# Hybrid RG-LRU and gated-delta step on eight cores: finer first transfers, eight input buffers, squares summed three tiles behind

## The chip, the cores and the metric

One Trainium2 chip. The kernel runs the same program on its 8 cores, each on its own data, with nothing exchanged between them. The metric is the device time of the slowest core in microseconds (us), the median of several executions. Engines are named as the profile names them: PE is TensorE (PEld its weight loads), DVE VectorE, ACT ScalarE, POOL GpSimd, SP SyncE, which here only issues transfers.

## The reference, cut to what matters

One layer of a decoder trunk over 1024 prompt positions and 8 sequences of 8 new positions. The layer's middle (convolutions, RG-LRU scan, chunked gated delta rule) is left out here. What the change touches is the very start: the RMS norm of the input and the product with the combined input projection.

```python
def rmsnorm(x, w):
    xf = x.astype(jnp.float32)
    y = xf * lax.rsqrt(jnp.mean(xf * xf, axis=-1, keepdims=True) + EPS)
    return (y * w.astype(jnp.float32)).astype(x.dtype)
...
        hn = rmsnorm(x, norm1[l])
        proj = hn @ w_in[l]
        xr, yr, qkv_raw, z, rest = jnp.split(proj, SPLITS[:4], axis=-1)
        ...
        x = x + jnp.concatenate([out_rg, out_gdn], axis=-1) @ w_out[l]
        hf = rmsnorm(x, norm2[l])
        x = x + (jax.nn.silu(hf @ w_gate[l]) * (hf @ w_up[l])) @ w_down[l]
```

All of it is float32.

## The kernel before, in words

Each core holds the input transposed: features on the 128 partitions, KT = 8 tiles of 128 features, T = 1032 columns (up to 1024 prompt positions and one sequence of 8). A column is scaled by norm1 before the product and by the root mean square only after it, so the product can begin before the sum of squares is known.

A product of float32 values is made of three products of parts: a value is split into a rounded high part (`ht[:, 0]`, `w_hi`) and the rest (`ht[:, 1]`, `w_lo`), and `mm3` adds hi·hi, hi·lo and lo·hi into one bank of PSUM (lines 124, 125 and 126). A weight unit is one column tile of `w_in`, 128 x 8 x 128 values, 512 KB. `w_raw`, `w_hi` and `w_lo` of it stand in a ring of NA = 4.

The first two weight units, 0 and 1 (two key heads), are multiplied together, feature tile by feature tile, in the order in which the input comes. For feature tile `f` PE waits for the high part (`ht_hi_done`) and the low part (`ht_lo_done`), and then does 18 products: 2 units, 3 column groups of 344, 3 products of parts. All eight tiles make 144. For one feature tile ACT makes the high part (`ht<-xs,norms`, line 1023), DVE the low part (line 1369), and POOL a scaled copy of the core's own last columns (`xq`, line 1811). For the sum of squares ACT squares the tile (line 1015, into `sqsum` for tile 0 and into one of 2 buffers `sqx` for the others) and DVE adds it to `sqsum` (line 1365), one tile behind its low part. `square(f)` waits from `f` = 3 on until the buffer's last square has been added.

The weights of units 0 and 1 are split in two pieces: feature rows 0 and 1 (128 KB a unit), and rows 2 to 7 (384 KB). ACT rounds a piece (`first_high`, line 1009) and DVE makes its rest (`first_low`, line 1357). These stand in ACT's and DVE's instruction order behind tiles 0 and 1.

SP issues in this order: norms, x tile 0, first pieces of units 0 and 1, x tile 1, second pieces, x tiles 2 and 3, two constants (`expo`, `cst`), x tiles 4 to 7, unit 2, nine small inputs, unit 3 and so on. The input stands in NX = 4 buffers `xs`, so x tile 4 waits until tile 0 has been used by ACT, DVE and POOL, and likewise 5, 6 and 7.

After the 144 products PE waits for the finished `sqsum`:

```python
            eng.wait_ge(first_in, NFIRST)
            eng.wait_ge(sqsum_done, KT - 1)
            for m in range(MT):
                mm = eng.matmul(psum[0:rows_of(m), 6, m:m + 1], sqsum[:, toks(m)], ones[:, 0:1], start=True, stop=True)
```

That is line 610, 18 short products (9, each of two passes) that sum over the features. Behind them stands the projection of the gates (lines 601 to 604, `gw`; its low part is made by DVE behind the last addition and behind the low part of unit 2), then the turning of the root mean squares to rows (lines 622 and 626), unit 2, the turning of the gates (line 634), and the rest: ten more large units with the convolutions and recurrences beside them, small units for the core's own 128 + 8 positions, the chunked delta rule, output projection and the feed-forward part (lines 971 and 988).

The buffers `xs`, `sqx` and `sqsum` lie where later tensors (`uu`, `rb_*`, and after the change also `vv` and `kk`) will stand.

## Time and profile before

| what | us |
|---|---|
| median of 3 executions | 450.77 |
| their lowest and highest | 449.22 and 501.68 |
| the profiled execution | 450.31 |
| its span, slowest core (core 3) | 448.5 |
| spans of the eight cores | 444.6 to 448.5 |
| PE busy on core 3 | 419.2 (93%) |
| DVE, ACT, POOL busy | 235.7, 176.6, 78.0 |

The profiled execution's own time is 450.31 us, and the span from the first to the last instruction of its slowest core is 448.5 us: 1.8 us lie around the span. Times in rows count from the span's start on that core. In a row of the timeline the first number is the start, the second the length; a PE product's length includes its way through the array, so the rate of products is read from start to start. "[5.96 <-DMA xs]" says how long the engine had been idle and what ended it.

### The profile page before, as it was taken

Reading aid. Unit: us, or ns where it says so; the run is one execution under the profiler, and the core shown is the slowest. Engines: PE = TensorE matmul, PEld = TensorE weight load, DVE = VectorE, ACT = ScalarE, POOL = GpSimd, SP = SyncE. Lnnn points to the kernel's source line nnn. Section 1 sums busy time; section 2 is a strip of 40 time slices with the busy share of each in tenths; the row PEclk is TensorE's granted clock in tenths of the full one; section 3 lists DMA queues with packets and bytes.
Section 4 is the critical chain, followed back from the end, with each engine's and each line's share of the span. In section 5 each row is a group of like instructions: output and inputs, shape, how many; then the busy total and the mean of one; then the engine's idle time right before and its main releaser. Section 6 shows DMA issues by size and latency. Waiting matters only on the chain.

```text
span 448.5 us, 7927 instructions; the slowest of 8 cores (444.6 to 448.5 us)
## 1 busy us (share of the span) xinstructions
PE 419.2 (93%) x3160; PEld 397.7 (89%) x3160; DVE 235.7 (53%) x459; ACT 176.6 (39%) x396; POOL 78.0 (17%) x129
## 2 busy tenths in 40 slices
PE   0999999999999999999989979799999999999993
PEld 0998898879998999999878868789999999999993
DVE  1891597427895789997887545754211111110002
ACT  4961576478315812723544586323200000011110
POOL 1323029000110430014264232320000000000000
PEclk9999989999999999999999989899999999999998
DMA  7852010100120242238703960469989888800001
GB/s 201 264 195 95 0 50 0 48 31 18 51 68 6 67 143 94 94 82 250 258 0 130 289 200 1 189 233 316 312 326 285 274 299 292 248 1 0 1 1 50
DMA packets 29252, 61.23 MB, mean 137 GB/s; under 512 B 12448, under 2 KB 14752, under 8 KB 29216
## 3 DMA queue, kind: packets, MB, share of 16 engines
q1 hardware_dynamic: 29216, 60.73, 42.2%
q8 instruction: 25, 0.41, 0.4%
q14 instruction: 11, 0.09, 0.1%
HBM read 58.53 MB, written 2.19 MB: 135 GB/s over the span
## 4 chain that ended last, share of the span: by engine, by line
PE 83%; DVE 8%; ACT 3%; issue 3%; DMA 2%; POOLq 0%; POOL 0%; DVEq 0%; SPq 0%; ACTq 0%
PE psum L971 18%; PE psum L124 9%; PE psum L988 9%; PE psum L125 9%; PE psum L126 9%; PE psum L742 4%; PE psum L701 3%; PE psum L879 3%; PE psum L800 2%; PE psum L788 2%; PE psum L748 2%; DMA xs<-in_x_t 2%; PE psum L674 2%; PE psum L773 2%; PE psum L686 1%
## 5 line engine op out<-in xcount | busy, mean ns | idle before, releaser
L124 PE MATMUL psum<-ht,w_hi 128*128 128x344 f32 x288 | 101.8, 354 | 11.4 <-DVE w_lo L1357 11.4
L125 PE MATMUL psum<-ht,w_hi 128*128 128x344 f32 x288 | 93.4, 324 | 0.0
L126 PE MATMUL psum<-ht,w_lo 128*128 128x344 f32 x288 | 93.4, 324 | 0.0
L971 PE MATMUL psum<-hfs,plain 128*128 128x136 f32 x704 | 81.9, 279 | 0.0
L971 PEld LDWEIGHTS psum<-hfs,plain 128*128 128x128 f32 x704 | 81.7, 190 | 0.0
L124 PEld LDWEIGHTS psum<-ht,w_hi 128*128 128x128 f32 x288 | 55.5, 193 | 14.9 <-issue 13.3
L125 PEld LDWEIGHTS psum<-ht,w_hi 128*128 128x128 f32 x288 | 55.5, 193 | 3.1 <-issue 1.9
L126 PEld LDWEIGHTS psum<-ht,w_lo 128*128 128x128 f32 x288 | 55.4, 192 | 0.0
L1778 DVE TENSOR_TENSOR gu<-psum,rs_own 128x272 f32<-128x272 f32 x22 | 9.7, 441 | 63.4 <-PE psum L971 63.4
L988 PE MATMUL psum<-hh,plain 128*128 128x136 f32 x352 | 42.1, 279 | 0.0
L988 PEld LDWEIGHTS psum<-hh,plain 128*128 128x128 f32 x352 | 41.4, 190 | 0.0
L1334 ACT ACTIVATE sg<-gu 128x136 f32<-128x136 f32 x22 | 7.0, 317 | 71.8 <-DVE gu L1778 71.8
L1754 DVE TENSOR_TENSOR xo<-xo,psum 128x136 f32<-128x136 f32 x16 | 4.7, 295 | 47.1 <-PE psum L988 39.2
L742 PE MATMUL psum<-xq,plain 128*128 128x140 f32 x192 | 24.4, 284 | 0.0
L742 PEld LDWEIGHTS psum<-xq,plain 128*128 128x128 f32 x192 | 23.4, 190 | 0.0
L1405 DVE SCALAR_TENSOR_TENSOR rb_xc<-raw,conv_w,rb_xc 128x1035 f32<-128x1035 f32 x12 | 17.4, 1450 | 5.3 <-ACT rb_xc L1055 5.2
L1405 DVE SCALAR_TENSOR_TENSOR kk<-raw,conv_w,kk 128x1035 f32<-128x1035 f32 x12 | 15.6, 1297 | 7.4 <-ACT kk L1058 7.2
L1830 POOL COPY states<-raw 128x3 f32<-128x3 f32 x12 | 4.3, 359 | 84.8 <-DVE raw L1396 84.8
L446 POOL TENSOR_TENSOR uu<-cst,d_all 128x512 f32<-128x512 f32 x8 | 10.3, 1292 | 45.4 <-PE psum L773 45.4
L788 PEld LDWEIGHTS psum<-uu,mp 128*96 128x96 f32 (+2 forms) x192 | 13.5, 141 | 5.0 <-issue 1.9
L788 PE MATMUL psum<-uu,mp 128*96 128x96 f32 (+2 forms) x192 | 16.0, 228 | 1.9 <-DVE uu L1589 1.5
L701 PE MATMUL psum<-rb_xc,rg_w 128*128 128x346 f32 (+1 forms) x48 | 17.0, 457 | 0.0
(244 smaller groups left out, 684.6 us busy)
## 6 DMA issues: line engine op xcount, KB each, us to landing
plain<-in_w SPq DMA_DIRECT2D x86, 512.0 KB, 5.8
w_raw<-in_w SPq DMA_DIRECT2D x10, 512.0 KB, 3.7
xs<-in_x_t SPq DMA_DIRECT2D x8, 516.0 KB, 7.2
w_raw<-in_w SPq DMA_DIRECT2D x2, 384.0 KB, 8.7
xo<-in_x_t SPq DMA_DIRECT2D x1, 544.0 KB, 8.4
out_y<-hf SPq DMA_DIRECT2D x2, 272.0 KB, 2.7
rg_w<-in_rg_w SPq DMA_DIRECT2D x1, 512.0 KB, 5.8
scratch_a<-uu SPq DMA_DIRECT2D x32, 16.0 KB
```

Of the source, the lines that this page charges most:

```text
L124: pe.matmul(out, w_hi, x_hi, start=start, stop=False)
L125: pe.matmul(out, w_hi, x_lo, start=False, stop=False)
L126: return pe.matmul(out, w_lo, x_hi, start=False, stop=stop)
L446: return eng.tensor_tensor(by_block(out), by_block(over(diag, P)), compact[:, t - 1, :, :].unsqueeze(2).to_broadcast([P, H, NB, BL]), ALU. ...
L701: eng.matmul(psum[:, gate_bank(j, n, q), 0:m], rg_w[:, j, q, :], rb_xc[:, a:a + m], start=True, stop=True).then_inc(gate_mm, 1)
L742: mm = eng.matmul(small_bank(u), plain[home(u)][:, f, :], xq[:, f, :], start=f == 0, stop=f == KT - 1)
L788: mm = eng.matmul(psum[0:n, 3, h * P + first:(h + 1) * P], mp[:, h, 0:n], inverse(t)[:, h, first:], start=True, stop=True)
L879: mm = eng.matmul(bank(b, P, NO), plain[home(u)][:, f, :], mixs[f], start=f == 0, stop=f == KT - 1)
L971: mm = eng.matmul(bank(2 * (f % 2) + q, P, NO), plain[home(u)][:, d, :], hfs[:, d, :], start=d == 0, stop=d == KT - 1)
L988: mm = eng.matmul(bank(4 + d % 2, P, NO), plain[home(u)][:, n % KT, :], hh[:, f, :], start=f == 0, stop=f == FT - 1)
L1405: eng.scalar_tensor_tensor(out=dst, in0=raw[u % 2][:, q:q + WC], scalar=taps(u, q), in1=dst, op0=ALU.mult, op1=ALU.add).then_inc(conv, 1)
L1778: eng.tensor_tensor(gu[b][:, :, :], psum[:, 2 * b:2 * b + 2, 0:NO], rs_own[:, :].unsqueeze(1).to_broadcast([P, 2, NO]), ALU.mult).then_inc ...
```

## The change

- Weights of units 0 and 1 come in three pieces: row 0, rows 1 to 3, rows 4 to 7 (`FIRST_ROWS = (0, 1, 4, KT)`), two transfers a piece, one for each unit. The last and largest piece stands behind x tile 3.
- x tile 0 comes in three transfers, one for each column group. Norms are issued by ACT instead of SP. `expo` and `cst` stand behind x tile 5.
- For feature tiles 0 and 1 (`PIECES = 2`) ACT and DVE make high and low parts by column group, and PE goes through group by group with both units.
- Eight buffers `xs`: no x tile waits for a buffer.
- Four buffers `sqx` (`NQX`). ACT's squares of tiles 0, 1 and 2 stand later, and from tile 4 on a square stands behind the next tile's high part. DVE adds square `f - 3` behind the low part of tile `f`, and the last three after the loop.

Line numbers below the touched places move, so line 610 and its like have other numbers in the changed kernel. The diff, cut to its core:

```diff
-NA, NX = 4, 4
-FIRST_ROWS = 2
+NA = 4
+FIRST_ROWS = (0, 1, 4, KT)
+PIECES = 2
+NQX = 4
...
+    E = Plan(nc, kv_at)
+    xs = [E(f"xs{s}", [P, T]) for s in range(KT // 2)]
     E = Plan(nc, early_at)
-    xs = [E(f"xs{s}", [P, T]) for s in range(NX)]
-    sqx = [E(f"sqx{s}", [P, T]) for s in range(2)]
+    xs += [E(f"xs{s}", [P, T]) for s in range(KT // 2, KT)]
+    F = Plan(nc, (kv_at + 4 * H * WC + 31) // 32 * 32)
+    sqx = [F(f"sqx{s}", [P, T]) for s in range(NQX)]
...
@@ SP @@
             def load_xs(f):
-                if f >= NX:
-                    eng.wait_ge(ht_lo_done, f - NX + 1)
-                    eng.wait_ge(xq_done, f - NX + 1)
-                    eng.wait_ge(sqx_done, f - NX + 1)
-                eng.dma_start(xs[f % NX][:, :], i["x_t"][f]).then_inc(xs_in[f % NX], 16)
+                eng.dma_start(xs[f][:, :], i["x_t"][f]).then_inc(xs_in[f], 16)
...
-            eng.dma_start(norms[:, :, :], i["norms"]).then_inc(norms_in, 16)
-            load_xs(0)
-            for u in range(2):
-                load_first(u, slice(0, FIRST_ROWS), first_w[u])
+            for n, (a, m) in enumerate(GROUPS):
+                eng.dma_start(xs[0][:, a:a + m], i["x_t"][0][:, a:a + m]).then_inc(xs_in[0] if n else norms_in, 16)
+                if n == 0:
+                    load_first(0)
             load_xs(1)
-            for u in range(2):
-                load_first(u, slice(FIRST_ROWS, KT), w_in[u])
+            load_first(1)
             load_xs(2)
             load_xs(3)
-            for dst, src in first_consts:
-                eng.dma_start(dst, src).then_inc(first_in, 16)
+            load_first(2)
             for f in range(4, KT):
                 load_xs(f)
+                if f == 5:
+                    for dst, src in first_consts:
+                        eng.dma_start(dst, src).then_inc(first_in, 16)
...
@@ PE @@
             for f in range(KT):
...
+                if f < PIECES:
                     for n in range(3):
-                        contract(u, n, f)
+                        eng.wait_ge(ht_hi_done, 3 * f + n + 1)
+                        eng.wait_ge(ht_lo_done, 3 * f + n + 1)
+                        for u in range(2):
+                            if n == 0:
+                                eng.wait_ge(first_hi, 2 * f + u + 1)
+                                eng.wait_ge(first_lo, 2 * f + u + 1)
+                            contract(u, n, f)
...
@@ ACT @@
             def square(f):
 
-                if f >= 3:
-                    eng.wait_ge(sqsum_done, f - 2)
-                eng.activation((sqx[f % 2] if f else sqsum)[:, :], xs[f % NX][:, :], ACT.Square).then_inc(sqx_done, 1)
+                if f >= NQX:
+                    eng.wait_ge(sqsum_done, f - NQX)
+                eng.activation((sqx[f % NQX] if f else sqsum)[:, :], xs[f][:, :], ACT.Square).then_inc(sqx_done, 1)
...
@@ DVE @@
-                if f >= 2:
-                    add_squares(f - 1)
+            for f in range(PIECES, KT):
+                eng.wait_ge(ht_hi_done, 2 * PIECES + f + 1)
+                low_input(f, 0, T)
+                if f == 3:
+                    first_low(2)
+                elif f > 3:
+                    add_squares(f - 3)
+            for f in range(KT - 3, KT - 1):
+                add_squares(f)
             add_squares(KT - 1)
```

On ACT, from the start of the program to the high part of x tile 4, before (`xs` numbers are buffers: the second `xs0` is tile 4):

```order
L1023 ACTIVATE ht_116<-xs0_117,norms_51 128x1032 [waits xs_in0,norms_in]
L1009 ACTIVATE w_hi0_94<-w_raw0_92 128x256 [waits first_w0]
L1015 ACTIVATE sqsum_123<-xs0_117 128x1032
L1023 ACTIVATE ht_116<-xs1_118,norms_51 128x1032 [waits xs_in1]
L1009 ACTIVATE w_hi0_94<-w_raw0_92 128x768 [waits w_in0]
L1015 ACTIVATE sqx1_122<-xs1_118 128x1032
L1023 ACTIVATE ht_116<-xs2_119,norms_51 128x1032 [waits xs_in2]
L1015 ACTIVATE sqx0_121<-xs2_119 128x1032
L1023 ACTIVATE ht_116<-xs3_120,norms_51 128x1032 [waits xs_in3]
L1015 ACTIVATE sqx1_122<-xs3_120 128x1032 [waits sqsum_done]
L1023 ACTIVATE ht_116<-xs0_117,norms_51 128x1032 [waits xs_in0]
```

And the same stretch of ACT in the changed kernel, from x tile 2 to x tile 4:

```order
L1037 ACTIVATE ht_116<-xs2_119,norms_51 128x1032 [waits xs_in2]
L1044 ACTIVATE sqsum_129<-xs0_117 128x1032
L1037 ACTIVATE ht_116<-xs3_120,norms_51 128x1032 [waits xs_in3]
L1033 ACTIVATE w_hi0_94<-w_raw0_92 128x512 [waits first_w2]
L1033 ACTIVATE w_hi1_97<-w_raw1_95 128x512
L1044 ACTIVATE sqx1_126<-xs1_118 128x1032
L1044 ACTIVATE sqx2_127<-xs2_119 128x1032
L1037 ACTIVATE ht_116<-xs4_121,norms_51 128x1032 [waits xs_in4]
```

Between the high parts of tiles 2 and 4 there stood three instructions, and there stand now six: the squares of tiles 0, 1 and 2 have moved here, and so have two pieces of weights.

On DVE, from the low part of x tile 3 to that of tile 5, before:

```order
L1369 SCALAR_TENSOR_TENSOR ht_116<-xs3_120,norms_51,ht_116 128x1032 [waits ht_hi_done]
L1365 TENSOR_TENSOR sqsum_123<-sqsum_123,sqx0_121 128x1032 [waits sqsum_done,sqx_done]
L1369 SCALAR_TENSOR_TENSOR ht_116<-xs0_117,norms_51,ht_116 128x1032 [waits ht_hi_done]
L1365 TENSOR_TENSOR sqsum_123<-sqsum_123,sqx1_122 128x1032 [waits sqsum_done,sqx_done]
L1369 SCALAR_TENSOR_TENSOR ht_116<-xs1_118,norms_51,ht_116 128x1032 [waits ht_hi_done]
```

And in the changed kernel, from the low part of x tile 4 to the last addition:

```order
L1406 SCALAR_TENSOR_TENSOR ht_116<-xs4_121,norms_51,ht_116 128x1032 [waits ht_hi_done]
L1415 TENSOR_TENSOR sqsum_129<-sqsum_129,sqx1_126 128x1032 [waits sqx_done]
L1406 SCALAR_TENSOR_TENSOR ht_116<-xs5_122,norms_51,ht_116 128x1032 [waits ht_hi_done]
L1415 TENSOR_TENSOR sqsum_129<-sqsum_129,sqx2_127 128x1032 [waits sqsum_done,sqx_done]
L1406 SCALAR_TENSOR_TENSOR ht_116<-xs6_123,norms_51,ht_116 128x1032 [waits ht_hi_done]
L1415 TENSOR_TENSOR sqsum_129<-sqsum_129,sqx3_128 128x1032 [waits sqsum_done,sqx_done]
L1406 SCALAR_TENSOR_TENSOR ht_116<-xs7_124,norms_51,ht_116 128x1032 [waits ht_hi_done]
L1415 TENSOR_TENSOR sqsum_129<-sqsum_129,sqx0_125 128x1032 [waits sqsum_done,sqx_done]
L1415 TENSOR_TENSOR sqsum_129<-sqsum_129,sqx1_126 128x1032 [waits sqsum_done,sqx_done]
L1415 TENSOR_TENSOR sqsum_129<-sqsum_129,sqx2_127 128x1032 [waits sqsum_done,sqx_done]
L1415 TENSOR_TENSOR sqsum_129<-sqsum_129,sqx3_128 128x1032 [waits sqsum_done,sqx_done]
```

Before, two additions (of squares 1 and 2) stood ahead of the low part of tile 4 and five behind it; now all seven stand behind it.

## Rows read from the trace of the kernel before

**Rows 1.** The page: the chain that ended last, by engine.

```profile
PE 83%; DVE 8%; ACT 3%; issue 3%; DMA 2%; POOLq 0%; POOL 0%; DVEq 0%; SPq 0%; ACTq 0%
```

**Rows 2.** The cores: spans and mean granted clock, cores 0 and 3.

```profile
core 0: 444.6 us, clock 0.990
...
core 3: 448.5 us, clock 0.985
```

**Rows 3.** The chain that ended last, its beginning (start, us, what).

```profile
1.17 6.93 DMA xs<-in_x_t
8.19 1.17 ACT ht L1023
9.38 1.29 DVE ht L1369
```

**Rows 4.** Timeline of core 3, PE: first products, change of speed, lines 610 and 634.

```profile
11.38 0.63 PE L124 MATMUL psum<-ht,w_hi 128*128 128x344 f32 x1 [11.38 <-DVE w_lo L1357]
...
15.24 0.49 PE L125 MATMUL psum<-ht,w_hi 128*128 128x344 f32 x1
15.53 0.38 PE L126 MATMUL psum<-ht,w_lo 128*128 128x344 f32 x1
15.74 0.32 PE L124 MATMUL psum<-ht,w_hi 128*128 128x344 f32 x1
15.90 0.32 PE L125 MATMUL psum<-ht,w_hi 128*128 128x344 f32 x1
...
36.03 1.96 PE L610 MATMUL psum<-cst,sqsum 128*128 128x1 f32 x18
...
53.86 2.07 PE L634 MATMUL psum<-expo,gt 16*128 16x8 f32 x18
```

**Rows 5.** Timeline of core 0, PE: lines 610 and 634.

```profile
33.58 1.97 PE L610 MATMUL psum<-cst,sqsum 128*128 128x1 f32 x18
...
51.41 2.07 PE L634 MATMUL psum<-expo,gt 16*128 16x8 f32 x18
```

**Rows 6.** Timeline of core 3, DVE, 10 to 34 us.

```profile
10.59 0.97 DVE L1357 TENSOR_TENSOR w_lo<-w_raw,w_hi 128x256 fp32r<-128x256 f32 x2
13.21 1.82 DVE L1357 TENSOR_TENSOR w_lo<-w_raw,w_hi 128x768 fp32r<-128x768 f32 x2
...
20.90 1.30 DVE L1369 SCALAR_TENSOR_TENSOR ht<-xs,norms,ht 128x1032 fp32r<-128x1032 f32 x1
...
29.78 2.56 DVE L1365 TENSOR_TENSOR sqsum<-sqsum,sqx 128x1032 f32<-128x1032 f32 x2
...
33.40 0.22 DVE L1379 TENSOR_TENSOR gw<-gw_raw,gw 128x64 fp32r<-128x64 f32 x1
```

**Rows 7.** Timeline of core 3, ACT, 9 to 16 us.

```profile
9.26 0.71 ACT L1009 ACTIVATE w_hi<-w_raw 128x256 fp32r<-128x256 f32 x2
...
11.87 0.83 ACT L1009 ACTIVATE w_hi<-w_raw 128x768 fp32r<-128x768 f32 x1
...
13.74 1.05 ACT L1015 ACTIVATE sqx<-xs 128x1032 f32<-128x1032 f32 x1
14.70 1.14 ACT L1023 ACTIVATE ht<-xs,norms 128x1032 fp32r<-128x1032 f32 x1
15.74 1.05 ACT L1015 ACTIVATE sqx<-xs 128x1032 f32<-128x1032 f32 x1
```

**Rows 8.** Stretches of core 3: us, busy of five engines, granted clock, DMA share, GB/s.

```profile
4.00:8.00 4.00, 0.00 (x0) 0.00 (x0) 0.00 (x0) 0.00 (x0) 0.00 (x0) 1.00 0.93 320
8.00:16.00 8.00, 4.62 (x17) 4.65 (x18) 5.34 (x7) 7.51 (x10) 2.18 (x4) 1.00 0.97 279
...
56.50:59.80 3.30, 3.30 (x14) 3.30 (x13) 3.23 (x3) 3.25 (x7) 0.00 (x0) 0.52 0.00 0
36.00:53.80 17.80, 17.43 (x122) 14.02 (x120) 7.23 (x13) 7.63 (x11) 4.08 (x10) 1.00 0.17 60
```

**Rows 9.** Timeline of core 3, POOL: the copy that x tile 2's landing released.

```profile
14.49 0.81 POOL L1811 TENSOR_TENSOR xq<-xs,norms 128x140 f32<-128x140 f32 x1 [3.53 <-DMA xs<-in_x_t]
```

More of the change, by code:

```diff
@@ L1003, in high_part, with first_high @@
                 eng.activation(w_hi, w_raw, ACT.Copy).then_inc(hi_done, 1)
-            def first_high(u, part, sem):
-                eng.wait_ge(sem, 16)
-                w_raw, _, hi = ring[u]
-                eng.activation(hi[:, part, :], w_raw[:, part, :], ACT.Copy).then_inc(first_hi[u], 1)
+            def first_high(p):
+                eng.wait_ge(first_w[p], 32)
+                for u in range(2):
+                    w_raw, _, hi = ring[u]
+                    eng.activation(hi[:, rows_first(p), :], w_raw[:, rows_first(p), :], ACT.Copy).then_inc(first_hi, 1)
@@ new lines, in _ @@
+            for n, (a, m) in enumerate(GROUPS):
+                if n == 1:
+                    xs_ready(eng, 0)
+                scale_input(0, a, m)
+                if n == 0:
+                    first_high(0)
+            xs_ready(eng, 1)
+            for a, m in GROUPS:
+                scale_input(1, a, m)
+            first_high(1)
+            xs_ready(eng, 2)
+            scale_input(2, 0, T)
+            square(0)
+            xs_ready(eng, 3)
+            scale_input(3, 0, T)
+            first_high(2)
@@ L1032, in _ @@
+            square(1)
+            square(2)
+            for f in range(4, KT):
+                xs_ready(eng, f)
+                scale_input(f, 0, T)
+                square(f - 1)
+            square(KT - 1)
             high_part(2)
@@ L1352, in _, with first_low, low_input @@
         def _(eng):
[L1353 to L1358 removed]
+            def first_low(p):
+                part = rows_first(p)
+                for u in range(2):
+                    w_raw, lo, hi = ring[u]
+                    eng.wait_ge(first_hi, 2 * p + u + 1)
+                    eng.tensor_tensor(lo[:, part, :], w_raw[:, part, :], f32(hi[:, part, :]),
+                                      ALU.subtract).then_inc(first_lo, 1)
+            def low_input(f, a, m):
+                eng.scalar_tensor_tensor(out=ht[:, 1, f, a:a + m], in0=xs[f][:, a:a + m], scalar=norms[:, 0, f:f + 1],
+                                         in1=f32(ht[:, 0, f, a:a + m]), op0=ALU.mult,
+                                         op1=ALU.subtract).then_inc(ht_lo_done, 1)
             def add_squares(f):
```

77 lines of the change are left out of this document (38 added, 39 removed).

## The prediction

> **What bounds the kernel now.** I read the spans of the cores first. The slowest, core 3, sets the metric with 448.5 us; core 0 needs 444.6 [rows 2]. Then the page's chain of waits: 83% of it is PE, 2% a DMA [rows 1]. So almost everything that is not a product lies hidden, and time can be won only where PE stands. The chain in order of time says where that is: it opens with 6.93 us of waiting for x tile 0, then ACT's high part (1.17) and DVE's low part (1.29) [rows 3]. The timeline of PE shows the first product at 11.38 us, after 11.38 us of idleness that the low part of the first weights ended; from there to line 610 at 36.03 it never stands [rows 4]. The 144 products of the first stretch thus take 24.65 us. Up to 15.5 us they start 0.29 us apart (15.24 to 15.53), the later ones 0.16 (15.74 to 15.90) [rows 4]: two to one, as its two clock levels of 1.2 and 2.4 GHz are. PE had been idle before. This slow opening moves along with the first product; the change does not remove it.
>
> Behind line 610 the program runs on rails. From line 610 to line 634 core 3 takes 17.83 us (36.03 to 53.86) [rows 4], core 0 also 17.83 (33.58 to 51.41) [rows 5]. From line 610 to the end of the span core 0 takes 411.0 and core 3 412.5 us [rows 2, 4, 5], with mean clocks of 0.990 and 0.985 [rows 2]. So 2.45 us of the 3.9 between these cores were there when they reached line 610. What counts is therefore when the slowest core reaches line 610, and this needs two things: the 144 products done, and the seven additions of squares done on DVE. Before, the second was early: the last two additions begin at 29.78 and take 2.56, so they end at 32.34, 3.7 us ahead of PE [rows 4, 6].
>
> **The change part by part.** *First transfers.* Before, x tile 0 (516 KB) had to land whole, at 8.10 [rows 3]. Now a third of it, 172 KB, is enough, 344 KB less. From 4 to 8 us the core takes 320 GB/s [rows 8], so this is 1.1 us: 7.0. Behind it stand two weight pieces of 64 KB: 0.4 us more, 7.4. The floor on the other side is no gain at all, if what takes the first microseconds is not bytes but delay; the ceiling cannot be far above 1.1.
>
> *First pieces of work.* ACT takes 0.36 us for 256 columns (0.71 for two) and 0.83 for 768 [rows 7], so 0.92 ns a column: 0.44 for 344 columns, 0.24 for 128, 0.48 for 384, 0.60 for 512. DVE takes 0.49 for 256 and 0.91 for 768 [rows 6]: 0.38 for 128; a low part of 344 columns about 0.5, a third of 1.29 and its share of the fixed cost. High part 7.0 to 7.5, low part to 8.0, `w_lo` of unit 0 to 8.4 (its `w_hi` is ready at 7.8, between). Before, PE began 0.3 us after the first `w_lo` (10.59 and 0.49 give 11.08; PE 11.38) [rows 4, 6]. So PE begins at 8.7, 2.7 us earlier. If it is fed without a gap it is done at 8.7 + 24.65 = 33.35.
>
> *Feeding.* Tile 4 is the narrow place, since six instructions of ACT now stand between the high parts of tiles 2 and 4. X tile 2 landed at 14.4 (POOL used it at 14.49 after waiting for it) [rows 9]. Ahead of it 1548 KB of input and 1024 KB of weights had to move; now the weights ahead are 128 + 384 = 512 KB. The 512 KB fewer are 1.6 us at 320 GB/s and 1.8 at the 279 of the next stretch [rows 8]; I take 1.6: 12.8. ACT's starts are 1.04 us apart behind a high part and 0.96 behind a square (13.74, 14.70, 15.74) [rows 7]. High 2 at 12.8, square 0, high 3 at 14.8, two pieces of 0.60 from 15.84, squares 1 and 2, high 4 at 18.96, ready at 20.1. No buffer holds x tile 4 back any more, so it has landed. DVE's low part 4 is ready at 21.4. PE wants tile 4 when four tiles of 18 products are left: 33.35 - 72 x 0.157 = 22.05. It just fits, with 0.6 us; the later tiles come 2.5 us apart against PE's 2.8.
>
> *The squares.* All seven additions now stand behind low part 4. From 20.90 to 32.34 DVE did four low parts and five additions without a pause [rows 6]: 11.44 / 9 = 1.27 us each. Now it has four low parts and seven additions from 20.15 on: 11 x 1.27 = 14.0, so 34.15, and line 610 at 34.2. PE, done at 33.35, waits 0.85 us here for a sum that was never late before. The four buffers `sqx` do not hold ACT up: the addition that frees one comes before its next use. The low parts of unit 2 and of the gates follow 1.28 us behind the additions (32.34 to 33.62 before [rows 6]), so 35.4, ahead of the end of line 610's 1.96 us [rows 4]: hidden by 0.7 us; if that cover goes, each tenth counts fully.
>
> *The rest.* More extra instructions (four high and four low parts by group, two weight pieces on each engine) lie in DVE's and ACT's waits before 20 us. Norms on ACT's queue cost nothing: ACT stands till 7 us anyway. `expo` and `cst` land behind tile 5 and are wanted at 34. POOL's copies are wanted much later. SP is no longer held by the buffers, so unit 2, the small inputs and unit 3 come earlier; nothing on PE waited for them.
>
> *The sum.* Line 610 moves from 36.03 to 34.2, 1.8 us. The remaining 412.5 us are unchanged. The profiled execution's own time of 450.31 becomes **448.5 us**. (Its time stands 0.46 below the median shown, 450.77.) Bounds: with no gain of bytes the additions start where tile 2 lands, at 14.4, and line 610 would be at 35.8, a gain of 0.2; with the sum of squares in time the gain is 2.7.
>
> **The rivals.** *A, all of it arrives:* the additions are done by 33.35 and line 610 moves by the whole 2.7 us: 447.6. It needs the transfers or ACT 0.85 us faster between tiles 2 and 4. For it: the 1.8 us that 279 GB/s would give. Against: ACT's seven starts there are its own work, not waits.
>
> *B, small pieces move badly (slower than before):* the opening transfers are 64, 172 and 192 KB instead of 128, 384 and 516, and share the front of the ring. If the 684 KB in seven such pieces ahead of and behind x tile 1 move at half of 320 GB/s, they take 2.1 us more, x tile 2 lands at 14.9, and the additions end at 36.3: 450.31 + 0.3 = 450.6, and slower with every further tenth. It decides once tile 2 lands after 14.6. Against it: bytes, not transfers, paced the stretches seen, which are 93 and 97% busy [rows 8]. No row shows pieces under 128 KB alone.
> The Trainium skill (DMA: Bandwidth & Descriptors, Bandwidth) speaks for B: it holds that transfers of 64 KB or less are ruled by descriptors, and lists 138 GB/s for 64 KB. By that figure, as an estimate, the 684 KB would take 5.0 us instead of 2.1, and the time would be 451.4.
>
> *C, the clock falls:* PE now stands 0.85 us and then does 1.96 us of one-column products. Behind the short products of line 634 the clock fell: 0.52 of full in the 3.3 us from 56.5, which costs half of them, 1.65 us [rows 8]. Behind line 610 alone it did not: 1.00 from 36 to 53.8 [rows 8]. With the wait ahead it may: 448.5 + 1.7 = 450.2.
> [...]
>
> *D, it does not do what it says:* the first third lands no earlier than the whole tile did, since delay and not bytes fills the first 8 us, and x tile 2 no earlier either: the gain is the 0.2 us of the bound, 450.1.
>
> **How the numbers follow.** The forecast gets 0.50, A 0.15, B 0.12, C 0.15, D 0.08. Four cases lie within 2.7 us of each other and B is open upwards. The forecast's own range is 447.9 to 449.6. The range must take in A, C, D and most of B, and the 1.5 us by which the cores differ behind line 610 [rows 2, 4, 5], since another core may be the slowest: 446.6 to 451.8. Two per cent, about what a measurement of this kernel can tell from no change, are 9 us; no case comes near. Faster by over 2%: 0.02, within 2%: 0.95, slower by over 2%: 0.03.
>
> **What would show it.** In the profile of the changed kernel: the first product on PE at 8 to 9.5 us; x tile 2's high part on ACT near 12.8 and tile 4's near 19; PE standing 0.5 to 1.3 us ahead of line 610's counterpart, released by DVE's last addition, near 34.2; 17.8 us from there to line 634's counterpart, or 19.5 if C is true. I am wrong if PE goes into the one-column products without a wait (A), if tile 2 lands after 14 (B or D), or if PE stands at tiles 1 to 7, which this sum puts at zero.

## The result and the profile after

The changed kernel takes 452.2 us (median of 6 executions, 451.25 to 453.01) where the kernel before takes 450.04 beside it: a ratio of 1.0037, 95% interval [1.0022, 1.0052]. It is slower, by 0.4%, and the forecast of 448.5 was wrong: the time lies above the range. Some executions of every kernel take 468 us and more because some of their cores run at a lower clock: the ratios, and the medians from here on, leave them out, and the profiles of numbers 2 and 9 are of such executions, whose first 45 us look like the others'. The profiled execution took 451.65 us, its slowest core, now core 5, 449.9.

The spans of two cores that are set side by side below:

```profile
core 0: 448.0 us, clock 0.985
...
core 5: 449.9 us, clock 0.982
```

Core 3 had set the metric with 448.5 [rows 2]. The chain that ended last, by engine, from the page:

```profile
PE 77%; DVE 10%; ACT 5%; issue 4%; DMA 2%; SPq 1%; POOLq 0%; POOL 0%; DVEq 0%; ACTq 0%
```

PE has gone from 83% of it [rows 1] to 77%, and DVE and ACT have 4 points more between them: PE now waits for them in places where it did not. The timeline of PE on core 5 shows where (start, length; in brackets the idle time and its releaser):

```profile
5.14 0.62 PE L126 MATMUL psum<-ht,w_hi 128*128 128x344 f32 x1 [5.14 <-DVE w_lo L1401]
...
8.41 0.62 PE L126 MATMUL psum<-ht,w_hi 128*128 128x344 f32 x1 [1.22 <-DVE ht L1406]
...
13.35 0.63 PE L126 MATMUL psum<-ht,w_hi 128*128 128x344 f32 x1 [1.16 <-DVE w_lo L1401]
...
16.92 0.49 PE L126 MATMUL psum<-ht,w_hi 128*128 128x344 f32 x1
17.21 0.46 PE L127 MATMUL psum<-ht,w_hi 128*128 128x344 f32 x1
17.50 0.33 PE L128 MATMUL psum<-ht,w_lo 128*128 128x344 f32 x1
17.66 0.32 PE L126 MATMUL psum<-ht,w_hi 128*128 128x344 f32 x1
...
35.62 2.04 PE L633 MATMUL psum<-cst,sqsum 128*128 128x1 f32 x18 [0.36 <-DVE sqsum L1415]
...
38.73 0.49 PE L626 MATMUL psum<-ht,gw 128*8 128x344 f32 x1
39.02 0.49 PE L624 MATMUL psum<-ht,gw 128*16 128x344 f32 x1
...
55.09 1.05 PE L657 MATMUL psum<-expo,gt 16*128 16x8 f32 x8
```

Three things are to be seen. The first product comes at 5.14 instead of 11.38 [rows 4], 6.2 us earlier and 3.6 earlier than forecast. But the short products (line 633, line 610 before) start at 35.62, only 0.4 before the old 36.03: PE stands at 8.4, at 13.4 and ahead of the sum, and its products start 0.29 us apart until 17.2 where that had ended at 15.5 [rows 4]. And from line 633 to line 657 (634 before) it takes 19.47 us instead of 17.83 [rows 4, 5]: behind the short products the gate products start 0.29 apart instead of 0.16. The stretches of core 5 name it (the granted clock is the third number from the right):

```profile
4.00:8.00 4.00, 2.06 (x6) 1.64 (x6) 1.38 (x4) 1.43 (x4) 0.42 (x1) 1.00 0.86 184
8.00:12.00 4.00, 3.58 (x12) 3.37 (x12) 2.31 (x5) 1.66 (x4) 0.42 (x1) 1.00 0.95 201
...
39.00:41.00 2.00, 2.00 (x8) 0.96 (x7) 0.76 (x1) 0.00 (x0) 2.00 (x6) 0.50 0.00 0
```

The granted clock is 0.50 from 39 to 41 us, the lower of the two levels (1.2 GHz), where before it was 1.00 from 36 to 53.8 [rows 8]. (From 4 to 12 us the same column reads 1.00, though the products also start 0.29 us apart there: it does not show the slow opening, which is read from the pace of the products.) The account of the slowest core is then: short products 0.4 us earlier, clock 1.6 later, the rest 0.2 later: 449.9 against 448.5.

On core 0, where the sum came just as PE had finished, the clock does not fall. From the short products to line 645 (622 before) it takes 7.01 us; these are its rows, and behind the last mark that of core 5, where it is 8.56 (x3 and x16 only say how many of 16 products fall into the view):

```profile
35.70 2.04 PE L633 MATMUL psum<-cst,sqsum 128*128 128x1 f32 x18
...
42.71 0.49 PE L645 MATMUL psum<-cst,rs_rep 128*128 128x128 f32 x3
...
44.18 1.95 PE L645 MATMUL psum<-cst,rs_rep 128*128 128x128 f32 x16
```

That distance, 6.9 to 7.0 or 8.4 and more, marks the fall on any core. Before it was 6.92 on all eight. After it is 8.53 to 8.57 on five (1, 3, 4, 5, 6).

On all eight cores the short products now start 0.14 to 0.15 us behind the end of the last addition, so on all eight PE waits for the sum. On five the wait is long enough to be listed (0.36 to 1.10 us). On cores 0, 3 and 6 it shows only from start to start: 0.19, 0.41 and 0.22 us from the last of the 144 products, where 0.16 is the pace. Core 3, on which the clock fell:

```profile
35.34 0.31 PE L128 MATMUL psum<-ht,w_lo 128*128 128x344 f32 x1
35.75 1.47 PE L633 MATMUL psum<-cst,sqsum 128*128 128x1 f32 x12
```

The other engines of core 5. ACT, from its start to the high part of x tile 4:

```profile
3.40 0.58 ACT L1037 ACTIVATE ht<-xs,norms 128x344 fp32r<-128x344 f32 x1 [0.73 <-DMA xs<-in_x_t]
4.36 0.51 ACT L1033 ACTIVATE w_hi<-w_raw 128x128 fp32r<-128x128 f32 x2 [0.38 <-DMA w_raw<-in_w]
7.08 1.05 ACT L1037 ACTIVATE ht<-xs,norms 128x344 fp32r<-128x344 f32 x2 [2.21 <-DMA xs<-in_x_t]
...
12.09 0.94 ACT L1033 ACTIVATE w_hi<-w_raw 128x384 fp32r<-128x384 f32 x2 [1.09 <-DMA w_raw<-in_w]
14.40 1.16 ACT L1037 ACTIVATE ht<-xs,norms 128x1032 fp32r<-128x1032 f32 x1 [1.38 <-DMA xs<-in_x_t]
...
20.41 1.15 ACT L1037 ACTIVATE ht<-xs,norms 128x1032 fp32r<-128x1032 f32 x1
```

And DVE, with the low part of tile 4 and the last four additions:

```profile
21.59 1.29 DVE L1406 SCALAR_TENSOR_TENSOR ht<-xs,norms,ht 128x1032 fp32r<-128x1032 f32 x1 [1.28 <-ACT ht L1037]
...
30.25 5.23 DVE L1415 TENSOR_TENSOR sqsum<-sqsum,sqx 128x1032 f32<-128x1032 f32 x4
35.40 1.22 DVE L424 TENSOR_TENSOR w_lo<-w_raw,w_hi 128x1024 fp32r<-128x1024 f32 x1
36.53 0.22 DVE L1437 TENSOR_TENSOR gw<-gw_raw,gw 128x64 fp32r<-128x64 f32 x1
```

The first third of x tile 0 is in at 3.40, the other two only at 7.08, the second weight pieces at 12.09, x tile 2 at 14.40. Each of ACT's waits is one for a transfer. The last addition ends at 35.48, 0.14 us before line 633.

### The profile page after: what moved, and what is told of

Same layout as the page of the kernel before. It is cut to its first block, busy times and chain, and to the rows that moved or that the text cites. A ratio compares the mean times of both kernels' runs of the same rounds, so it can differ in the third digit from the quotient of the medians.

```text
span 449.9 us, 7944 instructions; the slowest of 8 cores (443.3 to 449.9 us)
## 1 busy us (share of the span) xinstructions
PE 424.0 (94%) x3160; PEld 400.5 (89%) x3160; DVE 236.5 (53%) x465; ACT 177.3 (39%) x402; POOL 76.7 (17%) x129
## 4 chain that ended last, share of the span: by engine, by line
PE 77%; DVE 10%; ACT 5%; issue 4%; DMA 2%; SPq 1%; POOLq 0%; POOL 0%; DVEq 0%; ACTq 0%
PE psum L994 18%; PE psum L1011 9%; PE psum L126 7%; PE psum L128 7%; PE psum L127 7%; PE psum L765 4%; PE psum L724 3%; PE psum L902 3%; DMA xs<-in_x_t 2%; PE psum L823 2%; PE psum L811 2%; DVE sqsum L1415 2%; PE psum L771 2%; PE psum L697 2%; PE psum L796 2%
## 5 line engine op out<-in xcount | busy, mean ns | idle before, releaser
L126 PE MATMUL psum<-ht,w_hi 128*128 128x344 f32 x288 | 103.1, 358 | 7.5 <-DVE w_lo L1401 6.3
L127 PE MATMUL psum<-ht,w_hi 128*128 128x344 f32 x288 | 94.4, 328 | 0.0
L126 PEld LDWEIGHTS psum<-ht,w_hi 128*128 128x128 f32 x288 | 56.2, 195 | 11.9 <-issue 8.6
L127 PEld LDWEIGHTS psum<-ht,w_hi 128*128 128x128 f32 x288 | 56.3, 196 | 3.1 <-issue 1.9
L128 PEld LDWEIGHTS psum<-ht,w_lo 128*128 128x128 f32 x288 | 56.3, 195 | 0.0
L1463 DVE SCALAR_TENSOR_TENSOR rb_xc<-raw,conv_w,rb_xc 128x1035 f32<-128x1035 f32 x12 | 17.4, 1450 | 5.3 <-ACT rb_xc L1097 5.2
L1406 DVE SCALAR_TENSOR_TENSOR ht<-xs,norms,ht 128x344 fp32r<-128x344 f32 (+1 forms) x12 | 11.1, 945 | 11.7 <-ACT ht L1037 11.7
```

The costliest lines, as they stand in the source:

```text
L126: pe.matmul(out, w_hi, x_hi, start=start, stop=False)
L127: pe.matmul(out, w_hi, x_lo, start=False, stop=False)
L128: return pe.matmul(out, w_lo, x_hi, start=False, stop=stop)
L1406: eng.scalar_tensor_tensor(out=ht[:, 1, f, a:a + m], in0=xs[f][:, a:a + m], scalar=norms[:, 0, f:f + 1], in1=f32(ht[:, 0, f, a:a + m]), op ...
L1463: eng.scalar_tensor_tensor(out=dst, in0=raw[u % 2][:, q:q + WC], scalar=taps(u, q), in1=dst, op0=ALU.mult, op1=ALU.add).then_inc(conv, 1)
```

## The experiments

Fourteen runs. My first theory: the sum of squares comes just too late (the forecast's wait), PE stands before the short products, and the clock falls behind them (rival C). Its rivals: the transfers alone (B), or the buffers. "Gate products 6.9 us later" in the expectations is the distance from the short products to line 645. Each kernel's ratio is to the kernel before, run beside it on the same chip.

**1. The sums in the old order.** The changed kernel, but each square directly behind its tile's high part on ACT and each addition one tile behind on DVE. The part on DVE:

```diff
-                elif f > 3:
-                    add_squares(f - 3)
-            for f in range(KT - 3, KT - 1):
-                add_squares(f)
+                add_squares(f - 1)
```

> The changed kernel with ACT's squares and DVE's additions in the order of before (square f behind high part f, addition one tile behind its low part), all else as changed. Theory S (the late sums cost the time, by the wait ahead of the short products and by a clock that falls there): the last addition ends near 32 us instead of 33.3 to 35.5, no core waits ahead of the short products, the clock falls behind them on 0 or 1 of 8 cores instead of 5, and the time is 1.5 to 2 us below the changed kernel's 452.2, so about 450.4. Theory T (the small opening transfers cost it): the products of the first stretch still end at 34 to 35.7 and the clock still falls on about 5 cores, since what PE did before the short products is the same; 452 us.

449.8 us, ratio 0.999 [0.9977, 1.0004]. The clock falls on no core (6.94 on all), and the additions end at 31.6 to 33.6. So the order of the squares and additions is what makes the change slower. But the early start brings nothing either: on cores 0, 3, 5 and 7 the short products start at 35.6 to 36.0.

**2. The transfers of before, with the new sums.** x tile 0 whole, weights of units 0 and 1 in two pieces (rows 0 and 1, rows 2 to 7), constants behind x tile 3.

```diff
-FIRST_ROWS = (0, 1, 4, KT)
+FIRST_ROWS = (0, 2, KT)
...
-            for n, (a, m) in enumerate(GROUPS):
-                eng.dma_start(xs[0][:, a:a + m], i["x_t"][0][:, a:a + m]).then_inc(xs_in[0] if n else norms_in, 16)
-                if n == 0:
-                    load_first(0)
+            load_xs(0)
+            load_first(0)
```

> The changed kernel with the transfers of before: x tile 0 whole, weights in two pieces (rows 0 to 1, 2 to 7), constants behind x tile 3; eight buffers, work by column groups and the new order of squares stay. Theory T: the rate from 4 to 12 us goes back from about 200 to about 290 GB/s, x tile 2 lands where it did (14.4 us), the first product comes at 8 to 10.5 us instead of 5.1 to 5.8 and PE hardly stands afterwards, so the end of the 144 products is no later than in the changed kernel (34 to 35.7): the time is at or below 452.2. If the early start had been worth something after all, it is 1 us above. Theory S: the sums still end 1 to 3 us later than before, the wait and the falls of the clock stay, 452 us or more.

450.75 us from four executions, ratio 1.0021 [0.9995, 1.0046]: the interval holds no change and holds the changed kernel's ratio. The late sum had been expected to cost more, 452 us. On four cores PE waited for the sum, and on two of them the clock fell. It agrees with the late sum and proves little alone.

**3. Eight buffers alone.** The kernel before with `NX = 8`.

```diff
-NA, NX = 4, 4
+NA, NX = 4, 8
```

> The kernel before with eight input buffers alone. Both theories: x tiles 4 to 7 land up to 3 us earlier, nothing on PE waited for them, so 450.0 as before (ratio 0.998 to 1.002). If the crowding of the transfers that are no longer held back cost something, x tile 3 and the weights would land later and the time would rise by up to 1 us.

Ratio 1.0012 [0.9991, 1.0033], no fall: the buffers do nothing that can be measured.

**4. The kernel before with a late sum.** Six additions of 128x512 into a tile that nothing reads, ahead of the last addition. They read a constant, so DVE waits for the constants ahead of the low part of tile 7 (not shown in the cut).

```diff
+            for n in range(6):
+                if n:
+                    eng.wait_ge(pad, n)
+                eng.tensor_tensor(junk[:, :, :], cst[:, 0:H, :], cst[:, 0:H, :], ALU.add).then_inc(pad, 1)
             add_squares(KT - 1)
```

> The kernel before with six additions of 128x512 on DVE (about 0.65 us each, into a scratch tile) ahead of the last addition of squares, so that the sum is ready some 3.9 us later: PE waits 0.2 us (cores that began late) to 2 us (cores that began early) ahead of the short products. Theory S: the clock falls behind them on several of the 8 cores where it fell on none; the slowest core loses 1.5 to 2 us: 451.5 to 452.5. If the wait alone did not matter for the clock, only the cores that waited lose their wait, and as the slowest began late the time stays within 0.5 us of 450.

One execution, 452.48 us, so no ratio. That time proves nothing by itself: its slowest core, 5, is the one on which PE did not wait and the clock did not fall (first product only at 12.94 us). The trace says more. On seven cores PE waited for the sum, on six of them for 0.68 to 2.10 us. The distance behind is 8.53 to 10.02 on five of the seven and 7.0 on two; on core 5 it is 6.92. The first rows of core 0, timeline of PE:

```profile
35.69 2.76 PE L611 MATMUL psum<-cst,sqsum 128*128 128x1 f32 x18 [2.01 <-DVE sqsum L1366]
...
38.65 0.49 PE L604 MATMUL psum<-ht,gw 128*8 128x344 f32 x1
38.94 0.49 PE L602 MATMUL psum<-ht,gw 128*16 128x344 f32 x1
```

The late sum brings the fall into a kernel that has nothing else of the change.

**5. The changed kernel, its wait filled.** Twelve extra products of 344 columns, into a bank that nothing reads, between the 144 products and the wait for the sum.

```diff
             eng.wait_ge(first_in, NFIRST)
+            for n in range(12):
+                eng.matmul(psum[:, 7, 0:GROUP], ring[0][2][:, 0, :], ht[:, 0, 0, 0:GROUP], start=True, stop=True)
             eng.wait_ge(sqsum_done, KT - 1)
```

> The changed kernel with 12 more products of 344 columns (0.157 us each at full clock, 1.9 us in all) on PE between the 144 products and the wait for the sum, into a bank that the gates overwrite afterwards. Theory S with the clock (PE standing, or barely served, ahead of the short products is what lets the clock fall behind them): PE works through the wait, the sum has been ready for 0.8 us or more when the short products begin, the clock falls on 0 or 1 of 8 cores instead of 5; the time is the changed kernel's plus at most 1.9 us less the waits (0 to 1.1) less 1.6 us on the cores that had fallen: 451.5 to 452.5, so no slower in spite of the added work. Rival (the clock falls for what went before, the slow opening, or by chance): still 4 or 5 cores, 453.5 to 454.

451.2 us, a little under what was expected, ratio 1.0009 [0.9993, 1.0025]: with 1.9 us more of work it is no slower than the changed kernel (1.0037 above, 1.0024 in number 14). Core 5, timeline of PE:

```profile
35.43 2.06 PE L632 MATMUL psum<-ht,w_hi 128*128 128x344 f32 x12
37.32 1.97 PE L635 MATMUL psum<-cst,sqsum 128*128 128x1 f32 x18
39.22 0.33 PE L624 MATMUL psum<-ht,gw 128*16 128x344 f32 x1
39.39 0.32 PE L626 MATMUL psum<-ht,gw 128*8 128x344 f32 x1
39.55 0.32 PE L624 MATMUL psum<-ht,gw 128*16 128x344 f32 x1
```

The gate products start 0.16 apart, on all eight cores (distance 6.91 to 6.93). The short products now begin directly behind a product and 0.8 us or more behind the end of the sum, and they cost no clock. So the fall needs both, the short products and a sum that PE has to wait for, be the wait as short as on core 6 of the changed kernel (starts 0.22 apart).

**6. Each addition one tile earlier.** The changed kernel with additions two tiles behind.

```diff
                 if f == 3:
                     first_low(2)
-                elif f > 3:
-                    add_squares(f - 3)
-            for f in range(KT - 3, KT - 1):
+                if f > 2:
+                    add_squares(f - 2)
+            for f in range(KT - 2, KT - 1):
                 add_squares(f)
```

> The changed kernel with each addition of squares one tile earlier on DVE (two behind instead of three; ACT's order stays changed): the first addition fills DVE's wait of 1.3 to 1.5 us for high part 4, and the last ends 1.2 us earlier, near 32.1 to 34.3. Theory S: that is enough for most cores; no waits or under 0.2 us ahead of the short products, the clock falls on 0 to 2 of 8 cores, 450.2 to 451. Theory that ACT's late squares are what counts and not DVE's order: no change, 452.

449.7 us, ratio 0.9973 [0.9955, 0.9991], no fall on any core. Core 1, timeline of PE, with a distance of 6.91:

```profile
32.96 1.96 PE L633 MATMUL psum<-cst,sqsum 128*128 128x1 f32 x18
...
39.87 1.95 PE L645 MATMUL psum<-cst,rs_rep 128*128 128x128 f32 x16
```

The additions' place, one tile further up, is all that separates this kernel from the changed one: 0.6%. It is faster than the kernel before, by 0.3%.

**7 and 8. Buffers and column groups only, and then x tile 0 in three transfers.** Number 7 has the transfers of number 2 and the sums of number 1; number 8 adds this to it:

```diff
-            load_xs(0)
-            load_first(0)
+            for n, (a, m) in enumerate(GROUPS):
+                eng.dma_start(xs[0][:, a:a + m], i["x_t"][0][:, a:a + m]).then_inc(xs_in[0] if n else norms_in, 16)
+                if n == 0:
+                    load_first(0)
```

> The changed kernel with both the transfers and the sums of before: what is left of the change is the eight buffers and the work by column groups for tiles 0 and 1. Theory T: the first product comes at 7.1 to 9.1 us (chain of 1.7 us from landing instead of 3.0 to 3.3), PE is fed from then on without the gaps at 8 and 13 us, so the 144 products end at 32 to 34.5 us on all cores, 1 to 1.5 us sooner than before, and nothing falls behind the short products: 448.5 to 449.3. If what limits the end of the 144 products is the landing of x tiles 2 and 3 (14 to 15 us on the slower cores), the gaps come at 15 to 17 us instead and the time is 450 as in e1.

> As e7, but x tile 0 in three transfers, with the first third released by itself (weights in the two pieces of before). Theory T: the first product at 5.2 to 6.5 us, then a gap of 1 to 2 us until the rest of tile 0 has landed near 8, no gap at 13; the slow opening of PE is paid at least as long as in e7, and more bytes stand ahead of nothing: no better than e7, 448.5 to 450. If the early third is worth its 2 us, it is 1 us or more below e7.

Ratios 0.9982 [0.9949, 1.0014] and 0.9995 [0.9979, 1.0012]. Number 7 had been expected at 448.5 to 449.3 us and took 450.65: PE stands once more, for 0.2 to 2.7 us at 16.3 to 18.1 us, on all eight cores, as the other case of the expectation said. The split gives the first product at 5.6 to 6.4 us instead of 7.4 to 9.7, and the short products still come later, 34.8 to 37.3 instead of 33.3 to 36.4: the start is early, the end is not.

**9 to 11. x tile 0 whole, or in two.** All keep the three weight pieces. 9 has the tile whole and additions two behind, 10 the tile in two transfers (344 and 688 columns) and additions two behind, 11 the tile whole and additions one behind. The diff of 9 against number 6:

```diff
-            for n, (a, m) in enumerate(GROUPS):
-                eng.dma_start(xs[0][:, a:a + m], i["x_t"][0][:, a:a + m]).then_inc(xs_in[0] if n else norms_in, 16)
-                if n == 0:
-                    load_first(0)
+            load_xs(0)
+            load_first(0)
```

> The changed kernel with x tile 0 in one transfer again, its weights still in three pieces, and every addition one tile earlier on DVE. Theory (the three pieces of tile 0 cost some 290 KB of transfer by 12 us, about 1 us): bytes by 12 us near 2560 KB instead of 2160 to 2280, the first product at 7.0 to 7.5 us instead of 5.1 to 5.8, no gap at 8 to 9 us, x tile 2 landing about 1 us sooner on the slow cores, the short products from 34.0 at the latest, no core behind them with a fallen clock (gate products 6.9 us later), 449 us or below, ratio 0.993 to 0.998. Rival (the start at 5 us is worth what the bytes are, or the sharing between the cores of a pair decides): the short products start when they do with the tile in three pieces, ratio 0.997 to 1.002.

> The changed kernel with x tile 0 in two transfers (344 and 688 columns) and every addition one tile earlier on DVE. Theory (each extra piece of tile 0 costs transfer): between the two, bytes by 12 us near 2350 to 2450 KB, first product as with three pieces (5.1 to 6), one gap at 8 to 9 us, ratio 0.995 to 0.999. Rival (pieces don't matter, only that the first is small): bytes as with three, about 2200 KB, and a time within 0.3 us of it.

> The changed kernel with x tile 0 whole, its weights in three pieces, and the squares and additions in the order of the kernel before. Theory (the order of the sums matters only in that the last one must not come after TensorE): the same time as with additions two tiles behind, within 0.4 us, no clock fallen behind the short products, ratio 0.994 to 0.999. Rival (additions early on DVE delay the low parts that TensorE waits for): the short products start 0.3 to 1 us later than with additions two tiles behind, ratio 1.000 or more.

Ratios 0.9964 [0.9944, 0.9984], 0.9972 [0.9951, 0.9993] and 0.9977 [0.9957, 0.9997]. Number 9 has the lowest median of all, 448.85 against 450.44, but its interval overlaps those of 6, 10, 11 and 13, so which of them is best stays open. Its forecast of transfer was missed: 2410 KB by 12 us and not 2560, and x tile 2 at 13.8 to 14.4 on the slow cores, hardly sooner. So was that of number 10: 2232 KB and not 2350 to 2450, no more than with three transfers. The fall came on one core of number 9 (8.54), the only one of it where PE waited for the sum (the last addition ended 0.16 us before the short products), on none of 10 and 11.

**12 and 13. The early gaps filled.** Left open was why the early start arrives nowhere: through the slow pace that lasts to 17 or 19 us when PE stands at 8 and 13, or because the tiles set the end anyway. Three extra products in each of the two gaps, on number 1 and on number 6:

```diff
                     for n in range(3):
+                        if 3 * f + n in (1, 3):
+                            for _ in range(3):
+                                eng.matmul(psum[:, 7, 0:GROUP], ring[0][2][:, 0, :], ht[:, 0, 0, 0:GROUP], start=True, stop=True)
                         eng.wait_ge(ht_hi_done, 3 * f + n + 1)
```

> The changed kernel with its squares and additions in the order of before (no late sum) and three extra products of 344 columns, into a bank that nothing reads, in each of the two places where TensorE stood: behind the first third of x tile 0 (gap of 0.7 to 1.8 us at 8 to 9 us) and ahead of tile 1 (1.1 to 1.8 us at 13.5). Theory (the gaps keep the clock at half until 17 to 19 us on the slow cores, and this, not the idle time, eats most of the early start): the clock rises before 13 us on all cores, the short products start 1 to 3 us earlier than without the fillers on the slow cores (36.0 to 34 or less), ratio 0.993 to 0.997. Rival (the tiles' way through transfers, ACT and DVE sets the pace): the clock rises early but TensorE then stands as much longer at later tiles, short products at 35.5 to 36 on the slow cores, ratio 0.998 to 1.001.

> The same six extra products in the changed kernel with every addition one tile earlier on DVE. Theory (half clock from the gaps is the cost): TensorE gets to the end of its products earlier than the last addition (33 to 34.8 us), so a wait of 0.3 to 1.5 us opens ahead of the short products and the clock may fall behind them on some cores; 449 to 450.5 us, ratio 0.996 to 1.000. Rival (tiles set the pace): no wait opens there, the stretch ends when it does without the fillers, ratio 0.996 to 0.999.

Ratios 0.9985 [0.9965, 1.0005] and 0.9964 [0.9929, 1.0000], the same as without the fillers (0.999 and 0.9973) within the intervals. The pace now rises at 9.1 to 14.9 us on every core of number 12 instead of 12.1 to 19.1, and the short products start at 33.4 to 36.8 instead of 32.9 to 36.0. The means over the eight cores are 34.56 and 34.50. PE of core 3, the last of number 12 to reach the short products, stands later instead:

```profile
9.65 0.62 PE L126 MATMUL psum<-ht,w_hi 128*128 128x344 f32 x1 [1.68 <-DVE ht L1409]
...
13.22 1.06 PE L604 MATMUL psum<-ht,w_hi 128*128 128x344 f32 x3
14.31 0.53 PE L126 MATMUL psum<-ht,w_hi 128*128 128x344 f32 x1
14.69 0.32 PE L127 MATMUL psum<-ht,w_hi 128*128 128x344 f32 x1
...
18.91 0.39 PE L126 MATMUL psum<-ht,w_hi 128*128 128x344 f32 x1 [1.39 <-DVE ht L1409]
...
25.44 0.39 PE L126 MATMUL psum<-ht,w_hi 128*128 128x344 f32 x1 [0.63 <-issue]
```

The gain that the theory of the slow pace asked for, 0.993 to 0.997 for number 12, did not come. But the two profiles are not alike in what arrives. X tile 2 landed at 13.0 us in the mean of the cores in number 1 and at 13.7 in number 12, though their transfers are the same (POOL's copy of it starts as it lands). The four cores on which it lands late show what lies behind it. In number 1 (cores 0, 3, 5 and 7) PE does not stand again after 13.9 us, and from the landing to the short products it takes 21.0 to 21.8 us; in number 12 (cores 0, 3, 5 and 6) it takes 20.5. Core 5 of number 1, then of number 12:

```profile
14.53 0.42 POOL L1866 TENSOR_TENSOR xq<-xs,norms 128x140 f32<-128x140 f32 x1 [4.22 <-DMA xs<-in_x_t]
35.71 1.96 PE L633 MATMUL psum<-cst,sqsum 128*128 128x1 f32 x18
...
14.88 0.42 POOL L1869 TENSOR_TENSOR xq<-xs,norms 128x140 f32<-128x140 f32 x1 [4.59 <-DMA xs<-in_x_t]
35.41 1.96 PE L636 MATMUL psum<-cst,sqsum 128*128 128x1 f32 x18
```

So the fillers took 0.5 to 1.3 us off the way behind the tile on these cores, the tiles came later in that execution, and the times, good to 0.2%, or 0.9 us, cannot tell. What is shown is that with either pace the end is late on the cores on which the transfers are: in number 1 the short products start at 32.9 to 33.4 us where x tile 2 lands at 11.6 to 12.0, and at 35.6 to 36.0 where it lands at 14.0 to 14.6. Whether transfers, ACT or DVE hold them on a core was not separated, and that the slow pace costs nothing is not shown. In number 13 waits of 0.3 to 1.5 us for the sum had been expected; there were two of 0.1 us, and the clock fell on one of these cores.

**14. The changed kernel again,** beside numbers 9 to 11.

> The changed kernel itself, beside the three others on one chip. Every theory: ratio 1.002 to 1.006. The late sum theory: three to six of the eight cores show TensorE standing up to 1.2 us ahead of the short products or none, and the gate products 8.5 us instead of 6.9 to 7.0 us behind them; the short products from 33.5 to 35.8. If no core shows that fall and the ratio is still 1.003 or more, the fall is not what makes it slower.

451.73 against 450.44, ratio 1.0024 [1.0007, 1.0042]. PE waited for the sum on all eight cores, 0.61 to 1.09 us. Here the clock fell on two of them, 0 and 5, which are the two slowest (450.4 and 449.7 us), and deeper: the distance is 10.03. Core 0, timeline of PE:

```profile
35.87 2.80 PE L633 MATMUL psum<-cst,sqsum 128*128 128x1 f32 x18 [1.09 <-DVE sqsum L1415]
38.60 0.47 PE L624 MATMUL psum<-ht,gw 128*16 128x344 f32 x1
38.86 0.49 PE L626 MATMUL psum<-ht,gw 128*8 128x344 f32 x1
...
43.45 0.42 PE L626 MATMUL psum<-ht,gw 128*8 128x344 f32 x1
43.71 0.32 PE L624 MATMUL psum<-ht,gw 128*16 128x344 f32 x1
```

The fall now begins in the short products themselves (2.80 us instead of 2.04) and costs 3.1 us. Expected had been three to six cores at 8.5.

## Where the transfers went

The mean rate of the eight cores from 4 to 12 us, and the KB moved by 12 us (the rates of 0 to 4 and 4 to 12 times 4 and 8 us):

| kernel | x tile 0 | weight pieces | GB/s, 4 to 12 us | KB by 12 us |
|---|---|---|---|---|
| before | whole | 2 | 290 | 2552 |
| 3 (eight buffers) | whole | 2 | 285 | 2524 |
| 2 | whole | 2 | 270 | 2648 |
| 7 | whole | 2 | 254 | 2568 |
| 8 | three | 2 | 226 | 2276 |
| 9 | whole | 3 | 236 | 2412 |
| 10 | two | 3 | 238 | 2232 |
| 11 | whole | 3 | 237 | 2432 |
| after | three | 3 | 239 | 2276 |
| 6 | three | 3 | 224 | 2160 |

Seven profiles have the transfers of the changed kernel (it, 1, 5, 6, 12, 13 and 14), and they read 223 to 239 GB/s and 2160 to 2276 KB; so a difference of 120 KB between two rows says nothing. With either of the two cut finer, 120 to 390 KB less have moved by 12 us than before. Part of the lower rate may not come from the pieces: number 7 cuts nothing finer than before and has 254. The changed kernel needed 512 KB fewer ahead of x tile 2 and lost 276 of them; what is left is a landing 0.8 us earlier in the mean of the cores (13.1 instead of 14.0). But the rate is shared unevenly. Cores 4 and 5 of the changed kernel from 8 to 12 us differ most. Core 4 has

```profile
8.00:12.00 4.00, 2.93 (x10) 2.96 (x11) 2.87 (x6) 3.14 (x7) 0.69 (x2) 1.00 1.03 383
```

against the 201 GB/s of core 5 above. So it is in each of the pairs 0 and 1, 2 and 3, 4 and 5, 6 and 7: one core has 351 to 383, the other 200 to 205. In the kernels of the table with two weight pieces no core has less than 240 in that stretch; in all with three one of each pair has 160 to 235. The winners have x tile 2 at 11.8 to 12.4 us, where these cores had it at 13.4 to 14.2, the losers at 13.6 to 14.6, where they had it at 13.1 to 14.6. On the losers the changed transfers gave nothing, and the slowest core is one of them.

The Trainium skill (HBM Reference, Specifications (TRN2)) says that the two cores of a domain share its bandwidth, about 358 GB/s each when both stream. The trace fits a shared limit only in part: the four pairs got 556 to 584 GB/s together in this stretch, close to each other but under twice 358, and one core of each had nearly two thirds of it.

## Why the prediction was wrong, step by step

- *First product at 8.7:* it came at 5.06 to 5.78 on the cores. The first third landed at 3.40 on core 5 and not at 7.0; x tile 0's landing at 8.10 was not the sum of bytes at 320 GB/s, since a smaller first transfer ended much sooner. Nor is all of it the split: in numbers 2, 7, 9 and 11, where the whole tile is issued first and the norms by ACT, the tile was in by 4.6 to 6.6 us. That error was in the change's favour and gave nothing.
- *"If it is fed without a gap it is done at 8.7 + 24.65", and stands at tiles 1 to 7 put at zero:* this step failed. PE stood 1.2 us for the rest of x tile 0 and 1.2 for `w_lo` of rows 1 to 3, and the slow opening grew from about 15 products to 32, at 0.13 us each 2.2 us more. It took 30.5 us from the first product to the short ones. The early gaps and the slow pace could be filled (number 12), and the time did not change; the end stayed late where the transfers were late, and how much the pace adds to it stays open.
- *x tile 2 at 12.8:* this failed on the slow cores, 14.4 on core 5. "512 KB fewer at 320 GB/s" took a rate that did not hold: core 5 had 193 GB/s from 4 to 12 us. This is rival B's case, just under its own point of 14.6; that the size of the pieces is the cause is shown only in the mean of the cores, and the uneven share of a pair is a second cause that B did not have. It had been given 0.12. B's sum was also wrong in itself: seven pieces (three of 172, two of 64 and two of 192 KB) are 1028 KB and not 684, which is five of them. By its own rule of half of 320 GB/s they take 3.2 us more instead of 2.1, and B's time is 451.7 instead of 450.6. The figure of the Trainium skill (DMA: Bandwidth & Descriptors, Bandwidth), by which B was estimated at 451.4, asked for 2.9 us more for 684 KB; x tile 2 was 1.6 later than forecast. The rule that the Trainium skill gives there is for transfers under 64 KB, and no piece here is smaller than that.
- *High part 4 at 18.96, 6.2 us behind x tile 2:* the distance was right, 6.0 (14.40 to 20.41).
- *Eleven operations of DVE at 1.27:* right. From 21.59 to 35.48 they take 13.89 us, 1.26 each. So the sum was forecast to end at 34.15 and ended 1.3 later by the late tile alone. From the landing of x tile 2 to the short products cores 3, 5 and 6 take 21.18 us each, where the forecast had 21.4.
- *PE waits 0.85:* right in kind. 0.36 to 1.10 us on cores 1, 2, 4, 5 and 7, under 0.3 on 0, 3 and 6.
- *Gates' low parts hidden:* right. DVE ends them at 36.75, PE wants them at 37.60.
- *"The remaining 412.5 us are unchanged":* this failed. The forecast itself put a wait of 0.85 ahead of 1.96 us of one-column products, and that is the condition of rival C. It had been given 0.15; it came on five of eight cores, at 1.6 us against the 1.65 worked out. The length of the wait did not decide it: the clock fell on core 6 after hardly any. For C's chance one should have counted cores: the metric is a maximum over eight, and an event of 3 in 10 on a core, were the cores independent, happens on at least one of eight in 94 of 100 executions (1 - 0.7^8).

The sum again for core 5: forecast line 633 at 34.2, measured 35.62, 1.4 us from B; clock 1.6, from C; rest 0.2: 448.5 + 3.2 = 451.7, and the profiled execution took 451.65. B and C were priced as alternatives, and both came.

Counted over all 16 profiled executions of this case, PE waited for the sum on 31 of the 128 cores (the short products start more than 0.17 us behind the product before them and 0.14 to 0.16 behind the last addition), and the clock fell on 16 of these 31. On the other 97 cores it fell on none. The 31 are 27 cores in the four profiles with the sum late (the changed kernel, 2, 4 and 14), with 14 falls, and 4 in those with additions two behind (6, 9, 10 and 13), with 2. What decides between the 16 and the 15 is open, and the length of the wait does not: cores 2 and 7 of the changed kernel waited 0.66 and 0.51 us and did not fall, core 5 waited 0.36 and core 6 some 0.06 and did.

## What to carry to other kernels

An edit that lets a sum end just when the engine that wants it is free has no slack left: look at what that engine does next, and if it is short work, price the clock on the slowest of all cores and not on an average one. Moving an operation one place earlier, where there is slack elsewhere, can be worth more than a start that comes 5 us sooner. Here an earlier first product was worth nothing where the later tiles did not come earlier too, so follow the late arrivals, not the first.

## What the runs showed that was not expected

- The first 172 KB were in by 3.3 to 3.6 us on the cores of the changed kernel, where 516 KB had needed until 5.6 to 8.2. The mean rate from 4 to 12 us was 290 GB/s before and 223 to 239 with x tile 0 or the weights cut finer; some of the loss may come without finer pieces (254 in number 7).
- Between neighbouring cores the rate can split 383 to 201 GB/s for 4 us, seen in every kernel with three weight pieces. Why those and not the others was not tried.
- The fall behind the same 18 short products comes in two sizes, 1.6 us (distance 8.45 to 8.57) and 3.1 us (10.02 or 10.03), the second where the short products themselves were slow already (2.53 to 2.80 us).
- The slow opening has no fixed end: with the same transfers the pace of the products rose at 12.0 to 19.4 us, on late cores of the changed kernel at 17.4 to 18.6 and on two of number 14 already at 13.6 and 14.8.
